# A two-block transformer kernel: the RWKV inversion in 64-column chunk blocks, and the branch merge over four banks with GpSimd's additions

**Profiler page.** The page is one execution under the profiler, slowest core; times in us unless marked ns, Lnnn a source line. Parts: engine busy times, 40 slices in busy tenths (PEclk is TensorE's granted clock), DMA queues, the critical chain, the costliest instruction groups (busy, mean ns, idle before and its releaser), DMA issues.

```text
span 2540.8 us, 38174 instructions
## 1 busy us (share of the span) xinstructions
PE 2439.1 (96%) x15300; PEld 2141.6 (84%) x15300; DVE 1682.5 (66%) x2467; ACT 1280.2 (50%) x1939; POOL 22.4 (1%) x31
## 2 busy tenths in 40 slices
PE   7999989999999899999999999989999999999999
PEld 7987878889978788888888888888878888887887
DVE  5758677657667677766766676677657745565774
ACT  4435646545345544544444444455656545455553
POOL 1000000000000000000000000000000000000000
PEclk9999999999999999999999999999999999999999
DMA  7423257656233366676676676553435654343564
GB/s 232 129 61 122 92 163 197 188 164 173 72 98 100 132 180 191 179 196 191 177 198 191 183 199 189 183 175 116 143 117 164 190 188 144 117 166 116 164 184 149
DMA packets 477837, 401.11 MB, mean 158 GB/s; under 512 B 21056, under 2 KB 443200, under 8 KB 477552
## 3 DMA queue, kind: packets, MB, share of 16 engines
q1 hardware_dynamic: 475392, 391.42, 51.3%
q0 software_dynamic: 2288, 7.48, 0.9%
HBM read 397.80 MB, written 1.05 MB: 157 GB/s over the span
## 4 chain that ended last, share of the span: by engine, by line
PE 81%; DVE 11%; ACT 5%; issue 2%; DMA 0%; SPq 0%; DVEq 0%; ACTq 0%
PE bank L1238 21%; PE bank L896 21%; PE bank L1241 11%; PE bank L732 4%; PE bank L1041 3%; DVE WL L2101 3%; PE bank L735 2%; ACT WH L1537 2%; PE bank L842 2%; PE bank L1045 2%; PE bank L966 1%; PE bank L935 1%; PE bank L824 1%; PE bank L794 1%; PE bank L801 1%
## 5 line engine op out<-in xcount | busy, mean ns | idle before, releaser
L2101 DVE TENSOR_TENSOR WL<-RAW,WH 128x2048 fp32r<-128x2048 f32 (+2 forms) x375 | 845.1, 2255 | 501.2 <-ACT WH L1537 499.2
L1537 ACT ACTIVATE WH<-RAW 128x2048 fp32r<-128x2048 f32 (+2 forms) x375 | 707.4, 1886 | 305.7 <-PE bank L896 260.3
L1238 PE MATMUL bank<-XTB,WH 128*128 128x512 f32 x2336 | 585.0, 392 | 0.0
L1238 PEld LDWEIGHTS bank<-XTB,WH 128*128 128x128 f32 x2336 | 420.5, 189 | 75.6
L1241 PEld LDWEIGHTS bank<-XTB,WL 128*128 128x128 f32 x2336 | 318.7, 190 | 22.8
L1241 PE MATMUL bank<-XTB,WL 128*128 128x256 f32 x2336 | 325.7, 282 | 0.0
L1810 ACT ACTIVATE WK<-bank 128x256 f32<-128x256 f32 x308 | 101.3, 381 | 393.9 <-PE bank L1241 374.3
L2555 DVE TENSOR_TENSOR WK<-bank,WK 128x256 f32<-128x256 f32 x308 | 116.2, 419 | 63.7 <-ACT WK L1810 63.5
L896 PE MATMUL bank<-WL,HIDH 128*128 128x512 f32 x616 | 156.9, 392 | 0.0
L896 PE MATMUL bank<-WH,HIDH 128*128 128x512 f32 x616 | 155.6, 390 | 0.0
L896 PE MATMUL bank<-WH,HIDL 128*128 128x512 f32 x616 | 155.2, 389 | 0.0
(11 more groups left out here) (432 smaller groups left out, 3114.2 us busy)
## 6 DMA issues: line engine op xcount, KB each, us to landing
RAW<-in_exp_w SPq DMA_DIRECT2D x256, 512.0 KB, 4.4
RAW<-in_w_in SPq DMA_DIRECT2D x106, 512.0 KB, 4.6
RAW<-in_ffn_w_gu SPq DMA_DIRECT2D x88, 512.0 KB, 4.8
RAW<-in_ffn_w SPq DMA_DIRECT2D x66, 512.0 KB, 4.4
RAW<-in_ffn_w_down SPq DMA_DIRECT2D x44, 512.0 KB, 4.3
RAW<-in_xa_w_kv SPq DMA_DIRECT2D x32, 512.0 KB, 4.3
RAW<-in_od_w_in SPq DMA_DIRECT2D x24, 512.0 KB, 4.5
RAW<-in_ev_w_in SPq DMA_DIRECT2D x20, 512.0 KB, 4.6
```

The source lines that it names most:

```text
L1238: mm(dst[:, :], wh[:, k, e * P:(e + 1) * P], XTB[:, :, k, :], start=(k == 0), stop=False)
L1537: av(whi(u), raw(u), ACT.Copy).then_inc(sem("wh_ready"), 1)
L2101: v.tensor_tensor(wlo(u), raw(u), whi(u).bitcast(fp32), ALU.subtract).then_inc(sem("wl_ready"), 1)
```

**Old kernel.**

| what | value |
|---|---|
| median of 3 runs | 2546.87 us (2540.01 to 2547.31) |
| profiled execution, own time | 2542.54 us |
| its span | 2540.8 us |
| PE busy | 2439.1 us (96%) |
| DVE busy | 1682.5 us (66%) |
| ACT busy | 1280.2 us (50%) |
| POOL busy | 22.4 us (1%), 31 instructions |
| chain that ended last | PE 81%, DVE 11%, ACT 5%, issue 2% |
| mean granted TensorE clock | 0.991 |

**Computes.**

```python
def step(state, inp):
    r_t, w_t, k_t, v_t, kk_t, a_t = inp
    sa = jnp.einsum('bhvk,bhk->bhv', state, -kk_t)
    state = (state * w_t[:, :, None, :]
             + sa[..., None] * (kk_t * a_t)[:, :, None, :]
             + v_t[..., None] * k_t[:, :, None, :])
    return state, jnp.einsum('bhvk,bhk->bhv', state, r_t)
...
gates = jax.nn.sigmoid(p_gate.reshape(B, S, N_BRANCHES, D_MODEL) + gate_bias)
w_rows = split_cols(w_branch, MIX_WIDTHS, axis=0)
merged = jnp.zeros_like(x)
for i, (o, w) in enumerate(zip((o_swa, o_rwkv, o_fox, o_dsa), w_rows)):
    merged = merged + gates[:, :, i] * (o @ w)
return merged @ w_out
```

**Change tried.** Every tile of the inversion (XI, XIT, LM, T1, and the gram matrices MB and MK) keeps only the diagonal blocks: both chunks of a tile lie over each other on the partitions, with 64 columns. Each 128x128 product becomes two 64x64 ones, one on partitions 0 to 63 and one on 64 to 127. The constants (`levels`, `pair_incl`, `ident_chunk`) and the evictions shrink with them. The grams are computed for the diagonal blocks only, in an order that alternates partition halves, with fewer waits between heads. In the merge, the products go round four banks instead of two, VectorE only multiplies (into a buffer four deep), and GpSimd adds. At the edges, the splits of the first weights after attention and the opening of the raw gates are interleaved on ScalarE.

```diff
@@ TensorE, grams
-                    for i in range(8):
-                        h, t = i // 2, i % 2
...
-                        last = mm(half(GRAM_BANKS[4 * w + h])[:, t, :], BKT[hb:hb + HD, w, h // 2, t * P:(t + 1) * P],
-                                  ARF[hb:hb + HD, h // 2, t, :], start=True, stop=True)
+                    for p in range(2):
...
+                        for t in range(NT):
+                            for turn in range(2):
+                                for o in range(2):
+                                    h, b = 2 * p + o, CH * ((o + turn) % 2)
+                                    hb = HD * o
+                                    tok = slice(t * P + b, t * P + b + CH)
+                                    last = mm(half(GRAM_BANKS[4 * w + h])[b:b + CH, t, 0:P].rearrange("p (w n) -> p w n", w=2),
+                                              BKT[hb:hb + HD, w, p, tok], AR[hb:hb + HD, p, t, :, b:b + CH],
+                                              start=True, stop=True)
@@ TensorE, levels
+BLOCKS = (slice(0, CH), slice(CH, P))
                         for i in range(4 * g, 4 * g + 4):
-                            last = mm(bank[2 + g][:, (i % 4) * P:(i % 4 + 1) * P], LM[:, i, :],
-                                      ident if lv == 0 else XI[:, i, :], start=True, stop=True)
+                            for tb in BLOCKS:
+                                last = mm(bank[2 + g][tb, (i % 4) * CH:(i % 4 + 1) * CH], LM[tb, i, :],
+                                          ident_chunk[tb, :] if lv == 0 else XI[tb, i, :], start=True, stop=True)
...
-                                mm(bank[4 + g][:, (i % 4) * P:(i % 4 + 1) * P], XIT[:, i, :], T1[:, i, :],
-                                   start=True, stop=True)
+                                for tb in BLOCKS:
+                                    mm(bank[4 + g][tb, (i % 4) * CH:(i % 4 + 1) * CH], XIT[tb, i, :], T1[tb, i, :],
+                                       start=True, stop=True)
                         for i in range(4 * g, 4 * g + 4):
-                            last = mm(bank[6 + g][:, (i % 4) * P:(i % 4 + 1) * P], T1[:, i, :], XIT[:, i, :],
-                                      start=True, stop=True)
+                            for tb in BLOCKS:
+                                last = mm(bank[6 + g][tb, (i % 4) * CH:(i % 4 + 1) * CH], T1[tb, i, :], XIT[tb, i, :],
+                                          start=True, stop=True)
@@ TensorE, merge
+MERGE_BANKS = (0, 1, 6, 7)
-                                if j >= 2:
-                                    pe.wait_ge(sem("merge_taken"), j - 1)
+                                if j >= 4:
+                                    pe.wait_ge(sem("merge_taken"), j - 3)
                                 for e in range(2):
-                                    last = columns(half(j % 2)[:, e, :], u, range(k0, k0 + kn), (2 * fp + e) * P, OTS, o0)
+                                    last = columns(half(MERGE_BANKS[j % 4])[:, e, :], u, range(k0, k0 + kn), (2 * fp + e) * P, OTS, o0)
@@ ScalarE
-                        ahead(u0 + N_PROJ + j + 1)
+                        if j < N_GATES - 1:
+                            ahead(u0 + N_PROJ + j + 1)
...
-                for br in range(1, 4):
-                    if 4 * br + 3 >= RAW_GATE:
-                        ...
-                        av(raw_g, raw_g, ACT.Sigmoid).then_inc(sem("gates_open"), 1)
-                for n in range(1, 6):
+                ahead(u)
+                opened(1)
+                ahead(u + 1)
+                opened(2)
+                ahead(u + 2)
+                opened(3)
+                for n in range(3, 6):
                     ahead(u + n)
@@ VectorE, inversion
-                four = lambda x: x.unsqueeze(1).to_broadcast([P, 4, P])
-                quad = lambda b: bank[b][:, :].rearrange("p (i n) -> p i n", i=4)
+                four = lambda x: x.unsqueeze(1).to_broadcast([P, 4, CH])
+                quad = lambda b: bank[b][:, 0:4 * CH].rearrange("p (i n) -> p i n", i=4)
@@ VectorE, merge
                                 if br == 0:
-                                    signal(v.tensor_tensor(acc, g, half(j % 2), ALU.mult), "merge_taken")
+                                    v.tensor_tensor(acc, g, half(MERGE_BANKS[j % 4]), ALU.mult).then_inc(sem("merge_taken"), 1)
                                 else:
-                                    signal(v.tensor_tensor(tmp[:, j % 2, :, :], g, half(j % 2), ALU.mult), "merge_taken")
-                                    ins = v.tensor_tensor(acc, tmp[:, j % 2, :, :], acc, ALU.add)
...
+                                    if j >= 8:
+                                        dve.wait_ge(sem("merge_added"), 8 * L + j - 7)
+                                    v.tensor_tensor(MTMP[:, j % 4, :, :], g, half(MERGE_BANKS[j % 4]), ALU.mult)\
+                                        .then_inc(sem("merge_taken"), 1)
@@ GpSimd
-                nc.gpsimd.memset(G[:, 16:32, :], 0.0).then_inc(sem("grams_cleared"), 1)
+                nc.gpsimd.memset(G[:, 16:24, :], 0.0).then_inc(sem("grams_cleared"), 1)
...
+                for k in range(12):
+                    fp = (k % 2 + 2 * (k // 4)) if k < 8 else k - 8
+                    pool.wait_ge(sem("merge_taken"), 16 * L + k + 5)
+                    if k > 1:
+                        pool.wait_ge(sem("merge_added"), 8 * L + min(k - 1, 8))
+                    acc = MRG[:, 2 * fp:2 * fp + 2, :]
+                    nc.gpsimd.tensor_tensor(acc, MTMP[:, k % 4, :, :], acc, ALU.add)\
+                        .then_inc(sem("merged" if k >= 8 else "merge_added"), 1)
```

More of the change, by code:

```diff
@@ L59 @@
 CONST_SPEC = [("ident", P), ("bones", P), ("ones", P), ("rot", P), ("causal", S * NT), ("strict_incl", 2 * P),
-              ("chunk_keep", S * 2), ("tril", P), ("window", S * NT), ("admit", S * NT), ("prefix", S * NT),
-              ("levels", 6 * P), ("sel4", 4 * S)]
+              ("chunk_keep", S * 2), ("tril", P), ("pair_incl", 2 * CH), ("ident_chunk", CH), ("window", S * NT), ("admit", S * NT), ("prefix", S * NT),
+              ("levels", 6 * CH), ("sel4", 4 * S)]
 CONST_AT = {}
@@ L96, in shape_constants @@
     put("strict_incl", np.stack([same & (i[:, None] < i[None, :]), same & (i[:, None] <= i[None, :])], 1).astype(np.float32))
-    put("levels", np.stack([((i[:, None] // m) % 2 == 0) & (i[None, :] // m == i[:, None] // m + 1)
-                            for m in (1, 2, 4, 8, 16, 32)], 1).astype(np.float32))
+    ic, jc = i[:, None] % CH, np.arange(CH)[None, :]
+    put("levels", np.stack([((ic // m) % 2 == 0) & (jc // m == ic // m + 1) for m in (1, 2, 4, 8, 16, 32)], 1).astype(np.float32))
+    put("pair_incl", np.stack([ic < jc, ic <= jc], 1).astype(np.float32))
+    put("ident_chunk", (ic == jc).astype(np.float32))
     put("chunk_keep", np.broadcast_to((np.arange(2 * S) % CH != 0).astype(np.float32), (P, 2 * S)))
@@ L361, in program @@
         levels = const("levels").rearrange("p (l k) -> p l k", l=6)
+        pair_incl = const("pair_incl")
+        ident_chunk = const("ident_chunk")
         keep = const("chunk_keep")
@@ L375, in program @@
         TOK = wk(2048, 1536).rearrange("p (w t n) -> p w t n", w=3, t=NT)
[L376 to L379, removed]
+        XI = wk(3584, 512).rearrange("p (i n) -> p i n", i=8)
+        XIT = wk(4608, 512).rearrange("p (i n) -> p i n", i=8)
+        LM = wk(5632, 512).rearrange("p (i n) -> p i n", i=8)
+        T1 = wk(1024, 512).rearrange("p (i n) -> p i n", i=8)
         STB = [wk(at, 128).rearrange("p (f n) -> p f n", f=2) for at in (6656, 3584)]
@@ L385, in program @@
         SA = wk(1792, 256)
-        MB = G[:, 16:24, :].rearrange("p i (w n) -> p i w n", w=2)
-        MK = G[:, 24:32, :].rearrange("p i (w n) -> p i w n", w=2)
+        MBK = G[:, 16:24, :].rearrange("p (k j) (u x) -> p k (j u) x", k=2, u=2)
+        MB, MK = (MBK[:, k, :, :].rearrange("p i (w n) -> p i w n", w=2) for k in range(2))
         DT = G[:, 16:24, :]
@@ L415, in program @@
         HT = wk(3584, 512).rearrange("p (b n) -> p b n", b=2)
+        MTMP = wk(4096, 2048).rearrange("p (b h n) -> p b h n", b=4, h=2)
         UPS = wk(4096, 1024).rearrange("p (b e n) -> p b e n", b=2, e=2)
@@ L1057, in grams @@
                 def grams(w):
-                    for i in range(8):
-                        h, t = i // 2, i % 2
[L1061 to L1070, removed]
-                        last = mm(half(GRAM_BANKS[4 * w + h])[:, t, :], BKT[hb:hb + HD, w, h // 2, t * P:(t + 1) * P],
-                                  ARF[hb:hb + HD, h // 2, t, :], start=True, stop=True)
-                        if t:
-                            last.then_inc(sem("gram_psum"), 1)
+                    for p in range(2):
+                        if w == 0 and p == 0:
+                            pe.wait_ge(sem("bonus_taken"), L + 1)
+                            pe.wait_ge(sem("tok_ready"), 3 * L + 1)
+                        elif w == 0:
```

(45 more changed lines are left out.)

**Predicted.** The prediction took TensorE to bound both the inversion and the merge. Products 17.6 us, less 2 us of new waits, plus 6 us in the merge gave about 22 us off, 2525 us, with a range of 2510 to 2541.

**After the run.** The edit saved 1.2% of the run time.

The kernel after takes 2513.99 us, median of 4 runs (2511.15 to 2516.14), against 2543.94 us for the kernel before on the same chip. The ratio is 0.9882 with a 95% interval of 0.986 to 0.9904: 30 us less, 1.2%. The profiled execution has a span of 2510.2 us, against 2540.8 before, at the same mean granted clock of 0.991.

What follows compares the result with a forecast made beforehand.

Steps and rivals of the forecast that it cites:

- 15.6 of them from the inversion: Inversion, both layers: 17.6 us saved on products, less about 2 us given back for new waits.
- The products: Inversion: 120 products per layer go from 223 ns to 150 ns a pair, saving 8.8 us per layer, 17.6 in all.
- The place that the forecast read its pace from: State recurrence, 701.22 to 702.12 us: 24 records of 64x64 products on different blocks, 37.5 ns each.
- the forecast's 56: Inversion: 56 ns per 64x64 record if issued one after the other, four records making the same 223 ns.
- 2 us for waits: Inversion: about 2 us given back, as TensorE's fill work per level is unchanged and shorter products hide less.
- their waits were already covered: Gram products: claimed to change little because their waits were already covered; no saving in the sum.
- 3 us per layer: Merge: four banks and GpSimd additions remove 3.9 us of bank waits; the tail may lengthen by about 1 us.
- the forecast's 6 us for the merge: Merge, both layers: 3 us a layer saved by four banks and additions on GpSimd, 6 in all.
- The way to slower: Inversion and merge: blocks don't overlap, a GpSimd addition costs some 2.5 us, giving 2563 us; slower had chance 0.06.
- 17.6 - 2 + 6: Whole kernel: products save 17.6 us, new waits cost 2, merge saves 6; about 22 us, giving 2525 us.

**Why the prediction was right, and where it was off.**

The main cause of the 30 us is the inversion (of the triangular matrices of RWKV). It is bound by TensorE, and its 120 products of 128x128 per layer, half of whose elements are zeros, became 240 products of 64x64 that run in opposite corners of the array, two at the same time. The stretch from the first gram product to the state recurrence fell from 48.0 to 36.4 us in each layer, and with this part alone the kernel took 2521.4 us against 2544.3, a ratio of 0.9913. The forecast was 22 us for the whole change, 15.6 of them from the inversion. It had the mechanism, and was too small in nearly every term: the inversion gave 23.2 us.

**The products.** The forecast priced them at 223 ns before and 150 ns after (a product is two records of the trace, and four records of 37.5 ns were taken from a place in the recurrence where other 64x64 products overlapped), 8.8 us per layer. The mechanism was right, the size too small. In the trace of the kernel after, a set of 32 records takes 1.08 us, 34 ns each, and the sets of one layer take 6 x 1.08 us for the first product of each level, 4 x 2.02 us for the pairs after it and 1.08 us for the last: 15.6 us instead of 26.2, or 10.6 us less. The starts of the single records say why. One record of each block starts at the same time, within 7 ns, and the next two 58 ns later, so a record costs 29 ns and not 37.5. The place that the forecast read its pace from ends in five records without a partner, 58 ns apart, which made it look slower. When the same kernel issued four products of one block first and then four of the other, a record took 46 ns and the stretch 41.4 us: alternating the blocks is worth 5 us a layer. Without any overlap a record would cost 58 ns, the forecast's 56, and nothing would be gained on the products, which is an estimate from these starts.

**New waits in the inversion, and the gram products.** The forecast gave back 2 us for waits of TensorE on the copies, and put the gram products ahead of the levels at nothing, since "their waits were already covered". Neither held. TensorE waits 0.6 us per layer in this stretch, where it waited 0.5 before. The gram products are TensorE's own work and not a wait, and they take 2.3 us instead of 4.6. What was given back was something else: the fill pieces (parts of the gate projection that TensorE works on between the levels) take 17.8 us instead of 16.7, with the same work. These are counted from the start of one record to the start of the next, without the waits, and they make up the whole: 10.6 us less on the inversion's products, 2.3 less on the grams, 1.1 more on the fill pieces, 0.1 more of waits, 11.7 us less per layer (11.6 between the rounded marks). That the 2 us for waits nearly match the 2.2 us of the fill pieces of both layers is luck. The Trainium skill, "TensorEngine Tiling (Array Packing)", section "Key Properties", says that different tiles can execute in parallel and that changing the tiling mode drains the engine. The two blocks' records that start within 7 ns of each other agree with the first. A fill piece behind small products, for which the chain has 1.15 us instead of 0.95, agrees with the second.

**The merge.** In the merge the four branches' products are multiplied by their gates and added up. The forecast had 3 us per layer, from 3.9 us of vanished waits for a bank less 1 us of longer tail. The waits did vanish, but the tail grew by 2.9 us (TensorE's wait on the last low half of the merged rows, 4.8 instead of 1.9 us), since a GpSimd addition takes 1.30 us against VectorE's 0.69, and 2.3 to 3.3 us when it meets a weight split. So the banks with the additions alone gave hardly anything: 2542.3 us against 2544.3, a ratio of 0.9988 with 1 inside its interval. What made up for it has no term in the forecast: ScalarE's order. Before, a weight split of 1.90 us stood between two evictions of attention; TensorE waited 1.83 us behind it and then, in layer 1, ran for 6 us at a granted clock of 0.50. With the new order alone the kernel did not change measurably either (0.9993). The earlier start turned into a 2.1 us wait for VectorE, which paces the two-bank merge, and 8 us at a granted clock of 0.77 to 0.80 followed later in the merge. With the banks, GpSimd's additions and the new order together, but the old inversion, the kernel took 2538.4 us against 2547.2, a ratio of 0.9968, about 8 us. The traces have it that each of the two took away what hid the other's gain (1.8 us less and 1.5 us more alone, 10.4 us less together, from the recurrence to the output projection); the kernel times alone would also allow that they add. That the forecast's 6 us for the merge came near the 8 is luck: its tail was too short and the largest part was missing.

**The way to slower** that was named, blocks that don't overlap and an addition of 2.5 us, came true in neither half: the blocks overlap, and most additions take 1.3 us (16 of 24). GpSimd was still no help. With VectorE adding in the four banks the kernel took 2511.7 us, which can't be told from the 2514.0 of the kernel after.

**The sum.** 17.6 - 2 + 6 = 22 us were forecast (products, waits, merge), 23 + 8 = 31 measured part by part and 30 measured together. The range of 2510 to 2541 us held 2514, near its lower end.

**What to carry to other kernels.**

Where block-diagonal tiles are multiplied whole and TensorE is the bound, store the blocks on top of each other and issue their products alternately on opposite corners of the array: here 128x128 fp32 products of 223 ns became pairs of about 135 ns, and the order alone decided 5 of 11.6 us. Before a small part is dropped for showing nothing alone, look for the engine that paces the stretch: a freed start and a freed bank showed nothing measurable alone and 8 us together. And look at the end of the stretch before an addition moves to GpSimd: here the next stage's wait grew from 1.9 to 4.8 us, and the kernel was no faster than with VectorE adding.

**What the runs showed of the hardware.**

**GpSimd and VectorE block each other.** The chain of the kernel after has a GpSimd addition of 3.32 us, and VectorE's timeline has a split beside it:

```profile
852.16 2.77 DVE L2133 TENSOR_TENSOR WL<-RAW,WH 128x2048 fp32r<-128x2048 f32 x1 [0.60 <-ACT WH L1560]
```

```profile
852.75 3.32 POOL WK L674
```

The split usually takes 2.29 us. The addition before it ran until 852.75 us; 852.75 + 2.29 = 855.04, near the split's end at 854.93. The next addition then ends at 856.07, near 854.93 + 1.30. Both fit one operation waiting for the whole of the other. VectorE's gate multiplications, which read one operand from PSUM, ran beside the additions unchanged (673 to 689 ns). The Trainium skill, "SBUF — State Buffer", section "SBUF: two separate sides", describes this as an exclusive lock taken by a VectorE instruction with two SBUF inputs against a GpSimd one that reads SBUF; the trace agrees. The Trainium skill, "GPSIMD Engine Reference", section "Engine selection", gives about twice VectorE's time for two-input operations, and 1.30 against 0.69 us agrees too.

**Full clock can be lost behind short waits.** In layer 1, a wait of 1.83 us (before) and one of 4.8 us (after) were each followed by 3 to 6 us at a granted clock of 0.50. When pricing a wait, the slow stretch that can follow belongs in the sum: at 851 us it held 11 records per 2 us instead of 19. It does not always follow. With the inversion alone changed, layer 0 had the same wait of 1.8 us at the end of attention, and its merge started at full clock (third number from the end):

```profile
294.00:296.00 2.00, 1.25 (x7) 0.77 (x8) 1.72 (x1) 1.50 (x7) 0.00 (x0) 1.00 0.70 269
296.00:298.00 2.00, 2.00 (x18) 2.00 (x19) 1.24 (x2) 1.98 (x2) 0.00 (x0) 1.00 0.04 8
```

**Two 64x64 products on opposite blocks start together.** Their records start within 7 ns of each other, and the next record on the same block starts 58 ns later. Both blocks of a set write one PSUM bank, on different partitions, and run at this pace all the same.
